# Attention B: three PSUM banks for the transposed scores and one for the next head's row maxima, instead of two and two

## The diff under test

The ring of banks for the transposed scores grows from two to three (banks 1, 2 and 3), so the scores of slot t wait for the exponential of slot t-3 instead of t-2. The chunks of `approx` of heads 1 to 7 all use bank 0, so chunk a waits until chunk a-1 has been reduced, instead of chunk a-2. The first head's 12 chunks still alternate between banks 0 and 1, and the first transposed scores wait until all of them have been reduced. No instruction on data is added or removed.

```diff
-S_RING = 2
+S_RING = 3
...
+        def approx_bank(a):
+
+            return a % 2 if a < N_CHUNKS else 0
+
+        def st_bank(t):
+
+            return 1 + t % S_RING
...
@@ exp_b
-                p, sc = p_tile(t), PS[:, 2 + t % S_RING, :]
+                p, sc = p_tile(t), PS[:, st_bank(t), :]
...
@@ approx
                 if a >= 2:
-                    pe.wait_ge(approx_read, a - 1)
-                pe.matmul(PS[:, a % 2, 0:w], q[0:QK, n * P:(n + 1) * P], k[0:QK, c:c + w], start=True, stop=True
+                    pe.wait_ge(approx_read, a - 1 if a < N_CHUNKS else a)
+                pe.matmul(PS[:, approx_bank(a), 0:w], q[0:QK, n * P:(n + 1) * P], k[0:QK, c:c + w], start=True, stop=True
                           ).then_inc(approx_done, 1)
...
@@ scores_t
                 if t >= S_RING:
                     pe.wait_ge(p_ready, t - S_RING + 1)
-                out = PS[:, 2 + t % S_RING, c0:HALF]
+                if t == 0:
+                    pe.wait_ge(approx_read, N_CHUNKS)
+                out = PS[:, st_bank(t), c0:HALF]
...
@@ row_max
-                sc = PS[:, a % 2, 0:w]
+                sc = PS[:, approx_bank(a), 0:w]
```

## The computation

```python
def block(args):                       # one block of 128 queries, all heads
    qi, i = args
    q_chunk = (i * Q_BLOCK + jnp.arange(Q_BLOCK)) // CHUNK
    s = jnp.einsum('bqhd,bkhd->bhqk', qi, k).astype(jnp.float32) * scale
    s = jnp.where(key_chunk[None, :] <= q_chunk[:, None], s, -jnp.inf)
    p = jax.nn.softmax(s, axis=-1).astype(v.dtype)
    return jnp.einsum('bhqk,bkhd->bqhd', p, v)
```

## The kernel as it stood

| | |
|---|---|
| median of 3 executions | 1462.31 us (1461.17 to 1463.97) |
| profiled execution, own time | 1460.02 us |
| its span | 1458.2 us |
| TensorE busy in the span | 1414.5 us (97%) |
| VectorE busy in the span | 538.4 us (37%) |
| ScalarE busy in the span | 367.5 us (25%) |
| attention B's slots, 392 to 571 us: TensorE / VectorE / ScalarE busy | 168.28 / 119.40 / 96.08 us of 179 |

### Profiler output for the unedited kernel

How to read it: one execution, slowest core, us unless ns; L and a number is a source line. 1 busy time by engine, 2 the same in 40 slices (tenths; PEclk the granted TensorE clock), 3 DMA queues, 4 the chain that set the end, 5 groups by cost and what they waited for, 6 DMA issues and landing times.

```text
span 1458.2 us, 17282 instructions
## 1 busy us (share of the span) xinstructions
PE 1414.5 (97%) x6792; PEld 1157.6 (79%) x6792; DVE 538.4 (37%) x947; ACT 367.5 (25%) x811; POOL 525.7 (36%) x381
## 2 busy tenths in 40 slices
PE   6999999999899999999999999999999999999998
PEld 6998786777776666888888888888888888888887
DVE  5402715533577762464352222222222213222222
ACT  5113234642355553010123011020201103011020
POOL 2332823436274520464036061331505215061320
PEclk9999999999999999999999999999999999999999
DMA  7121231210110012735002020120301102020102
GB/s 232 34 58 40 63 101 45 76 58 30 39 43 16 9 16 60 234 101 214 18 28 88 15 87 29 44 72 0 101 14 58 58 29 72 14 86 30 43 29 101
DMA packets 98105, 90.45 MB, mean 62 GB/s; under 512 B 21376, under 2 KB 84352, under 8 KB 98048
## 3 DMA queue, kind: packets, MB, share of 16 engines
q1 hardware_dynamic: 97904, 89.17, 20.1%
q10 hardware_dynamic: 144, 0.52, 0.1%
HBM read 76.99 MB, written 12.62 MB: 61 GB/s over the span
## 4 chain that ended last, share of the span: by engine, by line
PE 86%; DVE 6%; ACT 3%; POOL 2%; issue 2%; DMA 1%; ACTq 0%; DVEq 0%; POOLq 0%
PE PS L1272 74%; PE PS L1466 3%; PE PS L1279 2%; PE PS L1365 1%; PE PS L1416 1%; PE PS L1446 1%; DVE uT_lo L1994 1%; PE PS L1447 1%; PE PS L1448 1%; PE PS L1367 1%; PE PS L1430 1%; PE PS L1402 1%; PE PS L1387 1%; DVE y_raw L1871 1%; ACT gate L1072 1%
## 5 line engine op out<-in xcount | busy, mean ns | idle before, releaser
L796 POOL TENSOR_SCALAR w_hi<-raw 128x1024 fp32r<-128x1024 f32 x64 | 74.3, 1160 | 408.1 <-PE PS L1272 407.5
L1994 DVE TENSOR_TENSOR uT_lo<-relu_sq,uT_hi 128x512 fp32r<-128x512 f32 x64 | 92.0, 1472 | 279.0 <-ACT uT_hi L1260 279.0
L1246 ACT ACTIVATE relu_t<-PS 128x512 f32<-128x512 f32 x64 | 34.8, 595 | 553.3 <-PE PS L1272 553.3
L2000 DVE TENSOR_TENSOR xr<-PS,xr 128x1024 f32<-128x1024 f32 x64 | 78.4, 1224 | 245.7 <-PE PS L1272 245.7
L798 POOL TENSOR_TENSOR w_lo<-raw,w_hi 128x1024 fp32r<-128x1024 f32 x64 | 159.5, 2492 | 5.3
L1272 PE MATMUL PS<-mT_hi,w_hi 128*128 128x512 f32 x512 | 160.3, 389 | 0.7 <-POOL w_lo L798 0.7
L1272 PE MATMUL PS<-mT_lo,w_hi 128*128 128x512 f32 x512 | 160.3, 389 | 0.0
L1272 PE MATMUL PS<-mT_hi,w_lo 128*128 128x512 f32 x512 | 160.2, 389 | 0.0
L1272 PE MATMUL PS<-w_hi,uT_hi 128*128 128x512 f32 x512 | 158.4, 391 | 1.7 <-DVE uT_lo L1994 1.7
L1272 PE MATMUL PS<-w_lo,uT_hi 128*128 128x512 f32 x512 | 157.8, 389 | 0.0
L1272 PE MATMUL PS<-w_hi,uT_lo 128*128 128x512 f32 x512 | 157.6, 389 | 0.0
(11 more groups left out here) (208 smaller groups left out, 2402.4 us busy)
## 6 DMA issues: line engine op xcount, KB each, us to landing
raw<-in_w_ff SPq DMA_DIRECT2D x64, 512.0 KB, 3.7
g_raw<-in_w_in SPq DMA_DIRECT2D x16, 512.0 KB, 3.9
gate_store<-gate SPq DMA_DIRECT2D x16, 512.0 KB, 2.6
x_in<-in_x SPq DMA_DIRECT2D x8, 512.0 KB, 10.8
gate_a<-gate_store SPq DMA_DIRECT2D x8, 512.0 KB, 6.9
gate_b<-gate_store SPq DMA_DIRECT2D x8, 512.0 KB, 5.4
raw<-in_w_out SPq DMA_DIRECT2D x8, 512.0 KB, 3.6
xr<-in_x SPq DMA_DIRECT2D x8, 512.0 KB, 7.7
```

Of the source, the lines that this page charges most:

```text
L796: pool.tensor_scalar(hi_ap, raw_ap, 1.0, 1.0, ALU.mult, ALU.mult).then_inc(hi_done, 1)
L1246: act.activation(relu_t[:, cols], PS[:, 2 * (j % 2) + h, :], ACT.Relu).then_inc(relu_ready, 1)
L1994: dve.tensor_tensor(uT_lo[:, j, cols], relu_sq[:, cols], uT_hi[:, j, cols], ALU.subtract).then_inc(uT_ready, 1)
L2000: dve.tensor_tensor(xr[:, t, :], pair(4 + 2 * (t % 2)), xr[:, t, :], ALU.add).then_inc(x3_added, 1)
```

## Timing with the edit

The edit cost 0.58% of the run time.

The changed kernel takes 1471.3 us (median of 4 executions, 1470.02 to 1472.42), the kernel before beside it 1463.0 us: a ratio of 1.0058, 95% interval 1.0041 to 1.0075. In a later comparison the same two kernels took 1471.98 and 1462.95 us, a ratio of 1.0070 (1.0050 to 1.0091). By the medians the change costs 8 to 9 us.

A forecast was written before the change was run, and what follows sets the result against it. TensorE was taken to bound attention B, busy 168.28 of 179 us. A cost of 8 us less a gain of 3.5 us made +4.5 us, so 1467 us, slower; the expected range was 1459 to 1475 us.

The forecast's parts named there:

- the 4.5 us of the sum: Whole kernel: 8 us of cost less 3.5 us of gain, so 4.5 us slower, 1467 us.
- its two terms: Attention B: cost of 8 us from waits for row-maxima reductions, gain of 3.5 us from a third scores bank.
- TensorE sets the pace and both waits lie in its path: Attention B: TensorE busy 168.28 of 179 us, VectorE 119.40, ScalarE 96.08; slack moves between two waits of TensorE.
- the single bank would cost 8 us: Row maxima: each chunk must be reduced before the next is multiplied; 8 us over six or so heads.
- 1.3 us in each of six heads: Where VectorE first does an output's 0.67 us normalisation: load at 475.72, reduction ending at 477.02 us, a 1.3 us stall.
- Elsewhere in that head reductions keep up or are late by some tenths: Rest of the head read for the 1.3 us stall: reductions in time or late by some tenths of a us.
- in a head without preparations the stall is absorbed: Same meeting, 540.97 against 541.73 us: TensorE idled 1.09 us before the next scores anyway; the third bank's gain there goes too.
- the third bank gives 3.5 us: Before the transposed scores: earlier issue recovers part of 9.4 us of exponential waits and 15.6 us idle; 3.5 us in all.
- 0.4 us in each of 8 heads: Transposed scores: the third bank's gain per head, put at 3.5 us in all.
- a part of a covered wait comes back one step later: Values behind the scores still wait for slot t-1's exponential; only three products cover a wait, part returns; no separate size.

## Looking back

### Why the prediction was right in direction and range, and wrong in its reasons

Forecast were 1467 us, between 1459 and 1475, slower. Measured were 1471.3 against 1463.0 us (and 1472.0 against 1463.0 in a later comparison): slower by 8 to 9 us, twice the 4.5 us of the sum and inside the range. That the sum came so near is in part luck, as its two terms were each looked for where they did not lie.

**The main cause of the loss** is the single bank for the row maxima: with it alone, and the scores left in two banks, the kernel took 1470.6 us, the whole loss. TensorE cannot issue a chunk of the next head's row maxima before VectorE has reduced the last one, and many reductions were late. The longest delays lie at the turn from one head to the next, and in the two slots behind it heads 1 to 6 together lost 6.1 of the 9.95 us by which attention B became longer in the profiled execution. VectorE there takes the preparations of a later head first, and these wait for ScalarE; where they take in a projection, as in heads 1 and 3, it is ScalarE's second pass over that projection (17.7 us of such waits from 400 us on). So a reduction started up to 2.54 us after its data were there, while it takes 0.69 us itself.

How much of the loss is due to that order is shown only within bounds. With all work kept, but VectorE's preparations moved behind the next slot's reduction, the first of these waits fell from 2.60 to 0.30 us; the changed kernel took 1463.0 us and the kernel before 1459.7, a loss of 3.3 us. But the reordering made a new wait for GpSimd in two heads. The changed kernel came to it 1.27 us later in one of them and waited 0.40 us there instead of 1.65, and alike in the other, so 2.5 us of what the single bank cost were hidden. Of the 9.95 us in the profiled executions the preparations' order therefore accounts for about 3.5 to 6 (an estimate from these numbers). Among the rest are waits behind the low part of an output, which took 2.08 us instead of 0.68 beside GpSimd; what they are worth in all was not separated.

**That TensorE sets the pace and both waits lie in its path** was right. The longer span (10.0 us) is the sum of longer heads, and the rest of the program kept its length.

**That the single bank would cost 8 us** was right in its sum: alone it cost 9.2 us (1470.6 against 1461.4). Where the 8 us were looked for was wrong. This is the step that failed. The prediction counted 1.3 us in each of six heads where the reduction stands behind the 0.67 us normalisation of an output. In the two slots around that place heads 1 and 3 became 0.87 us longer each, the others shorter, and heads 1 to 6 together 0.2 us longer, not 8. With that operation and its companion cut from 512 to 16 columns, the kernel before took 0.9946 and the changed kernel 1.0000 of the time of before: a loss of 7.9 us was still there, though beside GpSimd the cut operations still took up to 1.75 us. The stall was read from a timeline in which the normalisation was the last thing in front of the reduction; the preparations in front of that, and their wait for ScalarE, were passed over. "Elsewhere in that head reductions keep up or are late by some tenths" was wrong with it: in the kernel before, the last reduction of head 3, the very head that was read, already started 2.54 us after its data. With one bank the waits at the turns into heads 2, 3, 4 and 5 were 2.60, 1.99, 2.60 and 2.05 us.

**That in a head without preparations the stall is absorbed** was right for that place, in both such heads: they became no longer in the two slots around it. Head 6 lost 0.11 us in all. Head 5 lost 1.25 us elsewhere: its first slot became 1.78 us longer, behind the last preparation of head 4.

**That the third bank gives 3.5 us** was right for the bank alone and wrong in the sum (and 0.4 us in each of 8 heads are 3.2, not 3.5). With TensorE freed of every wait for the row maxima, three banks for the scores took 0.9972 of the time of before, 3.2 us less. Next to a single bank for the row maxima it gave nothing that can be measured: 1470.6 us with two banks for the scores, 1471.3 and 1472.0 with three. TensorE's idle time in front of the scores did fall, from 25.0 to 5.1 us without a DMA, but with the single bank alone it already fell to 10.1: TensorE now spends that time waiting for reductions. The two terms were added as if they lay in different places, and they lie one behind the other. The prediction had the start of this, that a part of a covered wait comes back one step later (at the exponential of slot t-2, not t-1 as it says, for the values and the scores alike). Without this error the sum would have been +8 and not +4.5 us, next to the measured value.

**The clock**, which the prediction did not have, fell behind one wait of 2.15 us in TensorE's product queue, to 0.50 between 453 and 456 us. It explains none of the loss to speak of: the head with that stretch became 1.60 us longer, the head with the same work and no such stretch 1.52.

The Trainium skill's page "Perfetto Trace Analysis", section "Matmuls", says that independent groups of matmuls should rotate through the PSUM banks, so that the evacuation of one overlaps the next. The trace agrees: before, a chunk went into the second bank 2.4 us ahead of the end of the last reduction, and with the rotation gone the same place became a wait of 2.60 us.

### What to carry to other kernels

A second bank is worth what its reader can be late, and that delay is set by what stands in front of the reader in its own queue and by what that in turn waits for, not by how long the read takes (0.69 us here, against a delay of 2.54). Before two banks become one, list for each read the operations ahead of it on its engine, and do not add gains and costs of two waits that follow one another on one engine. An experiment that cuts suspected work needs the same cut in the kernel before: without it, the 1461.8 us of the changed kernel with the outputs' work cut would have passed for proof. And a reordering can make a wait of its own that hides what it was to measure, as the one for GpSimd did here, so compare such a pair slot by slot and not by its total alone.

### What the runs showed of the hardware

TensorE's clock may fall behind a single wait, but need not. The changed kernel waited twice in the same way; the products that ended the two waits, and the window after the second:

```profile
451.60 0.33 PE L1438 MATMUL PS<-kT_hi,qT_hi 96*128 96x128 f32 x1 [2.15 <-DVE b_part L1862]
...
505.01 0.33 PE L1438 MATMUL PS<-kT_hi,qT_hi 96*128 96x128 f32 x1 [2.15 <-DVE b_part L1862]
```

```profile
505.00:508.40 3.40, 3.39 (x23) 2.81 (x23) 2.37 (x7) 1.79 (x4) 3.32 (x3) 1.00 0.06 5
```

After the first the granted clock was 0.50 from 453 to 456 us, after the second 1.00. In the kernel with no wait for row maxima and two banks for the scores, idle times of 2.50 and 1.67 us of the product queue were each followed by such a stretch, and another of 2.50 us was not. The Trainium skill's page "TensorE: Matmul & The Clock Gate", section "Part 1: The HAM clock gate", has the clock at either 1.2 or 2.4 GHz and never between; windows of 0.50 and 1.00 agree with that.

What such a stretch costs depends on what TensorE would have done in it: in the kernel without waits for the row maxima the head with it was 1.60 us longer than its twin (24.82 against 23.22 us), in the changed kernel 0.09 us (24.81 against 24.72), where the twin waited for VectorE instead.

VectorE's normalisation and low part of 64x512 numbers took 0.67 to 0.69 us in most places, and up to 2.08 us beside operations of GpSimd. Cut to 64x16 numbers they took 0.16 or 0.17 us in most places, and the low part once 1.75 us beside GpSimd. This is the changed kernel with that cut:

```profile
427.42 2.36 POOL L944 TENSOR_TENSOR yT_lo<-yTa,yT_hi 128x1024 fp32r<-128x1024 f32 x1
...
428.05 1.75 DVE L1888 TENSOR_TENSOR yT_lo<-y_raw,yT_hi 64x16 fp32r<-64x16 f32 x1
...
448.81 0.16 DVE L1888 TENSOR_TENSOR yT_lo<-y_raw,yT_hi 64x16 fp32r<-64x16 f32 x1
```

GpSimd's operation ends at 427.42 + 2.36 = 429.78 us and VectorE's at 428.05 + 1.75 = 429.80, so the small operation ended with the large one. The Trainium skill's page "SBUF — State Buffer", section "SBUF: two separate sides", says that a VectorE operation with two SBUF inputs and a GpSimd operation that reads SBUF take turns on a shared pair of ports, each for the whole instruction. The rows agree with that.
